# Prompt attention on one core: one reciprocal and one product per pair of steps, with ScalarE copying sums and heads out of PSUM

**Profiler page.** How to read it: one execution, slowest core, us unless ns; L and a number is a source line. 1 busy time by engine, 2 the same in 40 slices (tenths; PEclk the granted TensorE clock), 3 DMA queues, 4 the chain that set the end, 5 groups by cost and what they waited for, 6 DMA issues and landing times.

```text
span 2800.5 us, 33936 instructions
## 1 busy us (share of the span) xinstructions
PE 2382.3 (85%) x12922; PEld 2023.4 (72%) x12940; DVE 1612.1 (58%) x2215; ACT 479.1 (17%) x638; POOL 901.4 (32%) x713
## 2 busy tenths in 40 slices
PE   6979699999999767756799886759699999999997
PEld 4449549999999756633455443359599999999997
DVE  1055354899999957777787438351634343434435
ACT  3011240110023232211123212100200010101011
POOL 0034103333333144343232100343445445454542
PEclk8999769999999988867899958769899999999999
DMA  6641202233222132422120123451011101010101
GB/s 213 213 134 36 64 0 68 91 100 95 90 90 90 53 94 69 96 56 45 23 45 23 47 63 88 128 166 45 15 46 37 54 30 60 30 60 30 48 28 76
DMA packets 226716, 198.87 MB, mean 71 GB/s; under 512 B 24332, under 2 KB 211852, under 8 KB 226493
## 3 DMA queue, kind: packets, MB, share of 16 engines
q1 hardware_dynamic: 196186, 152.65, 19.3%
q10 hardware_dynamic: 30454, 45.31, 4.5%
HBM read 156.92 MB, written 41.13 MB: 71 GB/s over the span
## 4 chain that ended last, share of the span: by engine, by line
PE 18%; issue 17%; DVE 11%; POOL 9%; ACT 1%; ACTq 1%; POOLq 0%; DMA 0%; DVEq 0%
PE pj L231 7%; POOL d_hi L1817 3%; POOL d_lo L1818 3%; DVE region L1367 3%; POOL whi L1817 2%; PE px L1292 2%; DVE sP L836 1%; DVE m8b L835 1%; DVE cst L1341 1%; PE pj L1489 1%; PE pj L1259 1%; PE pj L1278 1%; PE pj L1279 1%; PE pj L1508 1%; DVE OC L403 1%
## 5 line engine op out<-in xcount | busy, mean ns | idle before, releaser
L231 PE MATMUL pj<-act_hi,whi 128*128 128x344 f32 x1344 | 430.7, 320 | 3.7 <-POOL wlo L214 2.3
L231 PE MATMUL pj<-act_hi,wlo 128*128 128x344 f32 x1344 | 429.9, 320 | 0.0
L231 PE MATMUL pj<-act_lo,whi 128*128 128x344 f32 x1344 | 429.6, 320 | 0.0
L206 POOL CAST whi<-raw 128x512 fp32r<-128x512 f32 (+2 forms) x108 | 76.6, 732 | 742.7 <-PE pj L231 571.3
L231 PE MATMUL pj<-ahi,whi 128*128 128x344 f32 x912 | 295.5, 324 | 20.0 <-POOL wlo L1818 17.3
L231 PE MATMUL pj<-ahi,wlo 128*128 128x344 f32 x912 | 292.9, 321 | 0.0
L231 PE MATMUL pj<-alo,whi 128*128 128x344 f32 x912 | 292.6, 321 | 0.0
L231 PE MATMUL pj<-u_hi,d_hi 128*128 128x344 f32 x768 | 247.0, 322 | 22.6 <-DVE tmp L1916 20.0
L231 PEld LDWEIGHTS pj<-act_hi,whi 128*128 128x128 f32 x1344 | 253.2, 188 | 4.8 <-issue 4.8
L1914 DVE SCALAR_TENSOR_TENSOR M<-pj,modT,M 128x688 f32<-128x688 f32 x136 | 126.6, 931 | 225.1 <-PE pj L231 225.1
L231 PEld LDWEIGHTS pj<-act_hi,wlo 128*128 128x128 f32 x1344 | 253.1, 188 | 0.0
(11 more groups left out here) (352 smaller groups left out, 4425.7 us busy)
## 6 DMA issues: line engine op xcount, KB each, us to landing
raw<-in_w_ada SPq DMA_DIRECT2D x24, 1024.0 KB, 5.2
raw<-in_w_in SPq DMA_DIRECT2D x40, 512.0 KB, 5.0
raw<-in_w_up SPq DMA_DIRECT2D x16, 1024.0 KB, 5.5
raw<-in_w_down SPq DMA_DIRECT2D x16, 1024.0 KB, 4.9
scr_g<-O ACTq DMA_DIRECT2D x16, 516.0 KB, 2.6
scr_c<-E ACTq DMA_DIRECT2D x16, 516.0 KB, 2.6
raw<-in_w_in SPq DMA_DIRECT2D x8, 1024.0 KB, 5.3
xb<-scr_c SPq DMA_DIRECT2D x8, 1024.0 KB, 6.3
```

The costliest lines, as they stand in the source:

```text
L206: ins = pool.tensor_copy(whi[:, hs, 0:kt, c0:c1], a)
L231: ins = pe.matmul(pj[:, hs, n, 0:W3], w[:, hs, k], a[:, k, c], start=(k == 0 and m == 0), stop=(k == kt - 1 and m == 2))
```

**Timings so far.**

- median of 3 runs: 2805.61 us (2805.25 to 2811.06)
- profiled execution, its own time: 2802.37 us
- its span: 2800.5 us
- mean granted TensorE clock: 0.91 of full speed
- PE busy: 2382.3 us (85%)
- DVE busy: 1612.1 us (58%)
- POOL busy: 901.4 us (32%)
- ACT busy: 479.1 us (17%)

**Task.**

```python
isc = jnp.einsum('bths,bth->bts', relu(q_idx . k_idx), iw)      # indexer, causal
top_val, top_idx = lax.top_k(isc, topk)
kg, vg = gather(k, top_idx), gather(v, top_idx)
s = jnp.einsum('bthgd,btjhd->bthgj', qg, kg) * HEAD_DIM ** -0.5
p = jax.nn.softmax(jnp.where(valid, s, -inf), axis=-1)
o = jnp.einsum('bthgj,btjhd->bthgd', p, vg)
...
merged = sigmoid(g_att) * att + sigmoid(g_ssm) * y
```

**Patch.** ScalarE now copies the sums of a step from `px` to `rs` and its heads from `px` to `on`, each as 64 x 512, after the second exponential of the next step (the first, where a step has one chunk). VectorE takes one reciprocal of 128 x 512, in place in `rs`, and one product of 128 x 512, in `on`, for the two steps of a pair; it does so behind the third maximum (`a == 2`) of every second step, where it did a step's finish behind the second (`a == 1`) of each. A buffer of `px` is given back by ScalarE's copies (`r`), where VectorE's product gave it back. `rs` has two buffers, one of them in the place of `away`; the maximum's elementwise output, which nobody reads, is written over its own input in PSUM, where it was written to `away` in SBUF.

```diff
-                rs, own4 = (region[:, 2 * KT * P + k * P:2 * KT * P + k * P + 4 * P] for k in (12, 16))
+                rs = [region[:, 2 * KT * P + 12 * P:2 * KT * P + 16 * P], cst[:, K_SIN:K_SIN + 4 * P]]
+                own4 = region[:, 2 * KT * P + 16 * P:2 * KT * P + 20 * P]
                 on = cst[:, K_COS:K_COS + 8 * P].rearrange("p (s c) -> p s c", s=2)
-                away = cst[:, K_SIN:K_SIN + D]
...
             def gate(f):
-                pool.wait_ge(AT["f"], 2 * f + 2)
+                pool.wait_ge(AT["f"], f + 1)
...
             def values(c):
                 if x == 0 and i >= 2:
-                    pe.wait_ge(AT["f"], i - 1)
+                    pe.wait_ge(AT["r"], 2 * (i - 1))
...
         def act_att(act, link):
-            for c in range(len(CHUNKS)):
+            def taken(i):
+                t, j, u = STEPS[i]
+                f = i // 2
+                own, other = half(u), half(1 - u)
+                act.wait_ge(AT["o"], chunks_before(i + 1))
+                if u == 0 and f >= 2:
+                    act.wait_ge(AT["mul"], f - 1)
+                act.activation(rs[f % 2][own], px[other, i % 2], ACT.Copy).then_inc(AT["r"], 1)
+                act.activation(on[own, f % 2], px[own, i % 2], ACT.Copy).then_inc(AT["r"], 1)
+
+            for c, (i, x) in enumerate(CHUNKS):
                 act.wait_ge(AT["st"], c + 1)
                 if c >= 3:
                     act.wait_ge(AT["o"], c - 2)
                 act.activation(PT[:, c % 3], pj[:, c % 2, 2], ACT.Exp, scale=ATT_SCALE).then_inc(AT["e"], 1)
+                if x == min(1, STEPS[i][0]) and i:
+                    taken(i - 1)
+            taken(N_STEPS - 1)
...
             def top(i, a):
-                dve.tensor_tensor_reduce(out=away[:, 0:w], in0=pjf[n % 2][:, 0:w], in1=mb[:, off(t):off(t + 1)], scale=1.0,
+                dve.tensor_tensor_reduce(out=pjf[n % 2][:, 0:w], in0=pjf[n % 2][:, 0:w], in1=mb[:, off(t):off(t + 1)], scale=1.0,
                                          scalar=-3.0e38, op0=ALU.add, op1=ALU.max, accum_out=mx[:, n:n + 1]).then_inc(AT["m"], 1)
...
-            def finish_step(i):
-                t, j, u = STEPS[i]
-                f = i // 2
-                own, other = half(u), half(1 - u)
-                dve.wait_ge(AT["o"], chunks_before(i + 1))
-                link(dve.reciprocal(rs[own], px[other, i % 2]))
-                if u == 0 and f >= 2:
-                    dve.wait_ge(AT["mul"], f - 1)
-                dve.tensor_tensor(on[own, f % 2], px[own, i % 2], rs[own], ALU.mult).then_inc(AT["f"], 1)
+            def finish(f):
+                dve.wait_ge(AT["r"], 4 * f + 4)
+                link(dve.reciprocal(rs[f % 2], rs[f % 2]))
+                dve.tensor_tensor(on[:, f % 2], on[:, f % 2], rs[f % 2], ALU.mult).then_inc(AT["f"], 1)
...
-                    if a == 1 and i:
-                        finish_step(i - 1)
+                    if a == 2 and i and i % 2 == 0:
+                        finish(i // 2 - 1)
```

More of the change, by code:

```diff
@@ L1137, in program @@
         s_ga, s_own = s_natd, sem("s_own")
-        AT = {n: sem("att_" + n) for n in ("kh", "kl", "q", "q0", "s", "m", "top", "turn", "hm", "st", "e", "o", "f", "g", "mul")}
+        AT = {n: sem("att_" + n) for n in ("kh", "kl", "q", "q0", "s", "m", "top", "turn", "hm", "st", "e", "o", "r", "f", "g", "mul")}
         GA_BASE = (48 * 5, 48 * 4)
```

**Predicted.** VectorE's finishes were taken to lie on the chain of waits early, TensorE to bound from 1480 us. Gains of 24, 4 and 2 us, less 3 and 1.2 us, net about 26 us: 2779.5 us, range 2767 to 2794 us.

**Effect.** The edit saved 0.58% of the run time.

| | before | after |
|---|---|---|
| median of 20 runs each | 2807.96 us | 2792.03 us |
| ratio, 95% interval | | 0.9942, 0.993 to 0.9955 |
| attention, in the profiled execution | 374.4 us | 359.8 us |

The kernel became faster by 0.58% (0.45% to 0.70%), 16 us of 2808. "Attention" is here the stretch from the start of ScalarE's first copy of the queries (L1315) to the end of GpSimd's last gated sum (L1231). Each figure of the attention is that of one execution, so a difference of 1 or 2 us between two of them proves little. The attention gained 14.7 us.

The account below looks back on a forecast made before the run.

Parts of the forecast that it names:

- The price of a finish: VectorE's reciprocal and product for a pair of steps: priced at 4.05 us, the same as for a single step.
- That the finishes lay on the chain: Chain of waits, 1363 to 1455 us: reciprocal 29.3%, about 27 us or eight reciprocals, so each finish there is on it.
- What a removed finish is worth: Up to 1363 us, some 12 to 13 steps: 6 finishes go, 24 us.
- TensorE's idle time (15 of 39 us): TensorE's idle time in the stretch up to 1363 us, taken to allow the 24 us gain there.
- the forecast's 4: From 1363 to 1405 us: 4 us gained, as the step without a finish soon becomes TensorE's.
- instead of -2: The stretch up to 1480 us, after the one from 1363 to 1405 us: 2 us gained.
- The copies: ScalarE's two copies, about 1.2 us, fit its idle time; short steps' finish may wait, 3 us; last finish 1.2 us later.
- The maximum's output in PSUM: Strongest way to slower: 0.82 us maxima half as long again, some 88 add 36 us, near 2816 us; slower 0.04.
- the 65 of the forecast: VectorE's work shed: 16 x 4.05 = 65 us, only part of it on the chain of waits.
- Forecast 30 us less 4: Gains of 24, 4 and 2 us, against 3 us waiting for copies and 1.2 us at the end: net about 26 us.

**Why the kernel became faster, and by less than forecast.**

The main cause: sixteen of the 32 finishes (a reciprocal and a product, 4.05 us) left VectorE, and where VectorE set the pace, the steps without a finish became shorter, by 21 us in all. Of that, 5.1 us were lost again in the steps that still have one, mainly because the finish was moved from behind the second row maximum to behind the third, and 1.2 us at the end. The attention went from 374.4 to 359.8 us, the kernel from 2808 to 2792 us (ratio 0.9942, 0.993 to 0.9955).

The forecast was a gain of 26 us, to 2779.5 us, with a range from 2767 to 2794 us. The gain was 16 us, and 2792 us lies 2 us inside the slow end of that range. The direction and the main cause were right; that the time still fell inside is owed to a wide range, since one cost that the runs show, the later place, stood in no term of the sum.

Below, a pass is VectorE's work from one write of the negated maxima into the query operand to the next: the four row maxima of one step, and the finish where one lies among them. They are counted from 0; after the change, the even passes from 4 on have a finish.

**The price of a finish: right.** A pair's finish was taken at the price of a single one, since the same 512 columns pass through twice the partitions: 3.35 us and 0.69 us were measured on 128 partitions, against 3.36 and 0.69 us on 64. On the product the Trainium skill, VectorE: DVE Perf Modes, section "The TRN2 errata — SBUF-src ops pay a fixed extra latency per instruction", gives 691 ns for a sum of two fp32 tensors of 512 columns; the trace's 692 ns agrees.

**That the finishes lay on the chain: right.** The reciprocals were 25.5% of the chain of waits before, from the start of the attention to 1500 us. With the copies on ScalarE kept and a reciprocal and a product taken for every step again, the gain was gone (ratio 1.0121, 1.008 to 1.0162; attention 409.8 us against 359.8). So it comes from the halved number, not from `px` being given back by ScalarE.

**What a removed finish is worth: too large.** The forecast took the full 4.05 us for six finishes in the short tiles, 24 us. The six passes in question (3, 5, ... 13) became 16.8 us shorter, 2.8 us each. The windows over these six passes, summed, before and after:

```profile
sum 57.23, PE 35.08 PEld 18.35 DVE 44.60 ACT 7.17 POOL 19.47; mean PE 5.85 PEld 3.06 DVE 7.43 ACT 1.19 POOL 3.25
```

```profile
sum 40.46, PE 35.44 PEld 18.91 DVE 20.08 ACT 13.09 POOL 16.20; mean PE 5.91 PEld 3.15 DVE 3.35 ACT 2.18 POOL 2.70
```

VectorE did lose 24.5 us of work there (44.60 to 20.08), but TensorE was busy for 35 us in them before and after, at the clock it was granted. All 24.5 us could not be gained at that clock: 32.7 us would have been left. The forecast let TensorE's idle time (15 of 39 us) stand for slack. Those 39 us hold about four passes, so that is some 3.7 us to a pass, less than one finish. And a part of TensorE's work is done at half its clock, behind some of its waits for VectorE's maxima. In the changed kernel, the windows of one pass with a finish and of the next, pass 9, show it:

```profile
1293.50:1298.30 4.80, 0.00 (x0) 0.00 (x0) 4.69 (x5) 0.00 (x0) 1.26 (x1) 0.76 0.00 0
1298.30:1302.00 3.70, 3.69 (x9) 2.47 (x9) 1.76 (x4) 1.50 (x3) 1.28 (x1) 0.50 0.00 0
1303.00:1306.00 3.00, 2.35 (x10) 1.24 (x8) 1.48 (x6) 0.60 (x1) 0.00 (x0) 1.00 0.00 0
```

VectorE runs the finish in the first window while TensorE does nothing (0.00 us busy of 4.80). In the second TensorE is busy throughout at a granted clock of 0.50, which is 1.2 GHz, and VectorE for 1.76 of 3.70 us; in the third the clock is 1.00, 2.4 GHz. This pass without a finish is thus TensorE's (6.14 of its 6.80 us busy), at the lower clock in its first part. The Trainium skill, TensorE: Matmul & The Clock Gate, section "What's actually happening", says that the throttled state is the default and that activity releases it; the trace agrees with that, with half the clock in the window behind the idle one. The next passes, 15 and 17, were priced nearly right, 4.5 us for the forecast's 4; passes 19, 21 and 23 gave +0.2 us instead of -2, but -2.4 us with the finish in its earlier place, on which more below.

**The later place of the finish: not priced at all.** The forecast counted VectorE's work and left out that behind the third maximum the finish must first wait for a third head, which TensorE makes one chunk later from the second tile on. The passes that keep a finish became 5.1 us longer in sum. With the finish behind the second maximum again and all else as in the change, they sum to 117.1 us, as before (117.0), and the attention takes 352.4 us; the kernel is 0.9918 (0.9896 to 0.9939) of the one before, an interval that overlaps the change's own. In that place the change thus gains 22 us of attention by the trace, near the forecast's 26, and the place takes 7.3 of them. Some 0.7 of the 5.1 us have another cause that the forecast didn't have either: the product lets GpSimd's gate begin, and VectorE's negation of the maxima then runs into it and lasts until it ends (0.85 us instead of 0.17 in pass 10).

In the kernel before, which has 32 finishes, that place alone costs far more: ratio 1.0106 (1.0083 to 1.0129), attention 398.3 us, with VectorE's wait for heads up from 42.7 to 77.1 us. TensorE's wait for the negated maxima in front of the turn shows the same, in the attention of the kernel before and of the same with the finish behind the third maximum:

```profile
L1265 PE MATMUL pj<-id4r,topc 128*128 128x512 f32 x32 | 21.0, 656 | 51.9 <-DVE topc L1351 51.9
```

```profile
L1265 PE MATMUL pj<-id4r,topc 128*128 128x512 f32 x32 | 21.4, 668 | 69.1 <-DVE topc L1351 69.1
```

and in the changed kernel, and the same with the finish behind the second:

```profile
L1265 PE MATMUL pj<-id4r,topc 128*128 128x512 f32 x32 | 21.5, 672 | 40.6 <-DVE topc L1366 40.6
```

```profile
L1265 PE MATMUL pj<-id4r,topc 128*128 128x512 f32 x32 | 23.6, 736 | 31.3 <-DVE topc L1366 31.2
```

51.9 us become 69.1 by the place alone; the change had 40.6, and gets 31.3 with the earlier place.

**The copies: the wait was too dear, the end was right.** The forecast gave 3 us to finishes that wait for ScalarE's copies. None of the first fourteen waited, and with every copy made twice the attention grew by 3.3 us. The stretch from the last pass to the end of the attention became 1.2 us longer, as forecast.

**The maximum's output in PSUM, the feared way to a slower kernel: cheap.** It was to cost half as much again per maximum, 36 us for 88 of them. A maximum of 640 columns took 832 ns instead of 822, and the read of its accumulator a mean of 134 ns instead of 82, which is some 8 us of VectorE's work over all 128 maxima; it is a large part of why VectorE lost 55 us of work and not the 65 of the forecast. With the maxima of the first four tiles writing to SBUF again the kernel was not faster (0.9962, 0.9946 to 0.9977): passes 2 to 7 became 2.8 us shorter, but TensorE then waited 3.55 us for the queries that GpSimd splits.

**The sum.** Forecast 30 us less 4; by the marks in the two traces: -16.8 - 4.5 + 0.2 in the steps without a finish, +5.1 in those with one, +1.2 at the end, which is -14.8, against -14.7 us of the whole stage. That the passes without a finish end at TensorE's pace was read from the traces; no run took TensorE's work away there. With GpSimd splitting the next queries before a tile's second gate the attention took 356.5 us, and with the reciprocal also cut in two halves, one for each step, 351.3 us, but the times of these two (0.9925 and 0.993) are not told apart. The earlier place and these two orders together were not tried.

**What to carry to other kernels.**

When work is taken out of a stage in which two engines wait for each other in turn, count what each pass falls to, not what the removed instructions took: here 4.05 us on the chain were worth 2.8 us where VectorE had set the pace, and nothing in the long tiles, where TensorE sets it. Where in a program-ordered stream a long operation stands is a change of its own, to be priced by what it has to wait for there: one position later cost 1% in a kernel in which no instruction became longer. Put a long operation into the gap in which its engine would wait for another one anyway.

**What the runs showed of the hardware.**

- VectorE's reciprocal goes by columns, not partitions: 3355 ns for 64 x 512, 3348 ns for 128 x 512, 1748 ns for 128 x 256 fp32, so 6.25 ns a column ((3348 - 1748) / 256) and about 0.15 us beside. The same number of columns in twice the partitions halves its cost per value.
- A reciprocal of 64 x 512 took 3355 ns from PSUM and 3345 ns from SBUF; a maximum that writes to PSUM instead of SBUF takes 10 ns more, but its accumulator read grew from a mean of 82 to 134 ns.
- VectorE's negation of four maxima (TENSOR_SCALAR, 128 x 4, SBUF to SBUF) took 0.17 us in the ten of the changed kernel's 32 passes in which no GpSimd instruction ran beside it. In the other 22 it began during a GpSimd instruction, ended within 0.04 us of that one's end and took up to 2.18 us.
